# Summing squares on TensorE alone instead of adding their tiles on VectorE and GpSimd first

## What was changed

The adds of squared tiles on VectorE (9 pairs, for the second norm, the third and the final one) and on GpSimd (4 pairs, for the SSD groups) are dropped. TensorE sums all four squared tiles of a group instead, accumulating in PSUM: where one matmul with the ones stood, four stand (for the final norm eight narrow ones where two stood). In the side stream of TensorE the SSD sums stand two quarters earlier in their group; S5 begins after 4 quarters instead of 6, so that all of its steps on TensorE come two quarters earlier, and the first SSD group waits for 10 quarters instead of 8 after them.

```diff
--- before.py
+++ after.py
@@ -524,13 +524,6 @@
                 if k >= 2:
                     pool.wait_ge(sem("s5_out"), k - 1)
                 pool.dma_start(tab[:, k % 2], rot_kept[k]).then_inc(sem(f"rot_in{k % 2}"), 16)
-
-            parts = E[0][:, :, :].rearrange("p a b -> p (a b)").rearrange("p (a b) -> p a b", a=4)
-            for i in range(GROUPS):
-                pool.wait_ge(sem("y_squares"), i + 1)
-                tt(parts[:, 0:2, :], parts[:, 0:2, :], parts[:, 2:4, :], ALU.add)
-                pool.tensor_tensor(parts[:, 0, :], parts[:, 0, :], parts[:, 1, :], ALU.add
-                                   ).then_inc(sem("y_squares_summed"), 1)
 
             pool.wait_ge(sem("x_saved"), 16)
             pool.wait_ge(sem("merged"), 4)
@@ -1063,12 +1056,6 @@
                 dve.wait_ge(psum_free(1), r.q + 4)
                 gains(ph, 3)
 
-            def add_squares(k, n):
-
-                dve.wait_ge(sem("squares"), squares_of(k, n + 1))
-                link(dve.tensor_tensor(sq[:, 0:2, :], sq[:, 0:2, :], sq[:, 2:4, :], ALU.add))
-                dve.tensor_tensor(sq[:, 0, :], sq[:, 0, :], sq[:, 1, :], ALU.add).then_inc(sem("squares_summed"), 1)
-
             later = []
 
             def taps(i, g, part):
@@ -1174,8 +1161,6 @@
                                 if later:
                                     later.pop()()
                                 next(side, None)
-                                if ph.norm is not None and s == 2 and 2 * i + g > 0:
-                                    add_squares(ph.norm, 2 * i + g - 1)
                                 if ph.wide and gg == 1 and s == 1:
                                     add_kept(ph, 2 * i, 1)
                         if g == 1:
@@ -1733,16 +1718,16 @@
             def sum_group(k, n):
 
                 if n < 3:
-                    pe.wait_ge(sem("squares_summed"), 3 * (k - 1) + n + 1)
-                for j in range(4 if n == 3 else 1):
+                    pe.wait_ge(sem("squares"), squares_of(k, n + 1))
+                for j in range(4):
                     if n == 3:
                         pe.wait_ge(sem("squares"), squares_of(k, 4 + j))
                     if k < 3:
-                        ins = mm(pe, mps[:, 2, 0:S], ones[:, :], sq[:, j, :], n == 0, n + j == 6)
+                        ins = mm(pe, mps[:, 2, 0:S], ones[:, :], sq[:, j, :], n + j == 0, n + j == 6)
                     else:
                         for c in range(2):
                             ins = mm(pe, mps[:, 2, c:c + 1], sq[:, j, P * c:P * c + P], ones[:, 0:1],
-                                     n + c == 0, n + j == 6)
+                                     n + j + c == 0, n + j == 6)
                 if n == 3:
                     ins.then_inc(sem("sum_squares"), 1)
 
@@ -1991,7 +1976,7 @@
                             yield
 
                     b_t, c_t = bc[:, i, :], bc[:, GROUPS + i, :]
-                    yield from quarters_of_gates(2 if i else 8)
+                    yield from quarters_of_gates(2 if i else 10)
                     if i == 0:
                         pe.wait_ge(sem("xbc_ready"), 6)
                         pe.wait_ge(sem("s5_y"), UT)
@@ -2036,11 +2021,13 @@
                             at_ = S * (j % 2) + P * c
                             ins = pe.transpose(mps[:, j // 2, at_:at_ + P], ytok[:, c, P * j:P * j + P], ident[:, :])
                     ins.then_inc(sem("y_features"), 1)
-                    yield from quarters_of_gates(8)
-                    pe.wait_ge(sem("y_squares_summed"), one)
+                    yield from quarters_of_gates(6)
+                    pe.wait_ge(sem("y_squares"), one)
                     sq = E[0][:, :, :].rearrange("p a b -> p (a b)")
-                    mm(pe, mps[:, 2, 0:S], ones[:, :], sq[:, 0:S], True, True).then_inc(sem("y_sums"), 1)
-                    yield from quarters_of_gates(2)
+                    for j in range(4):
+                        ins = mm(pe, mps[:, 2, 0:S], ones[:, :], sq[:, S * j:S * j + S], j == 0, j == 3)
+                    ins.then_inc(sem("y_sums"), 1)
+                    yield from quarters_of_gates(4)
 
             def s5_bu(k):
                 if k == 0:
@@ -2062,7 +2049,7 @@
 
             def s5():
 
-                for _ in range(6):
+                for _ in range(4):
                     yield
                 s5_bu(0)
                 for k in range(UT):
```

## The program it belongs to

```python
def rms_norm(x, g):
    y = x * rsqrt(mean(x * x, axis=-1) + EPS)
    return y * g

x = x + 0.5 * g1 * swiglu(mod(rms(x)))                # FFN 1
P = mod(rms(x)) @ W_in                                # z, xBC, dt, u, gate_A, gate_B
A = (ssd(conv(xBC), dt) * silu(z), RMSNorm per group of 512 channels) @ W_A
B = glu(gelu(s5(u)))                                  # diagonal complex scan, 8 steps of 128 channels here
x = x + g2 * ((sigmoid(gate_A) * A + sigmoid(gate_B) * B) @ W_o)
x = x + 0.5 * g3 * swiglu(mod(rms(x)))                # FFN 2
out = rms_norm(x)
```

## The kernel as it stood

| | |
|---|---|
| median of 3 runs | 2481.75 us (2480.38 to 2482.97) |
| the profiled execution: time, span | 2482.97 us, 2481.2 us |
| TensorE busy (PE) | 2390.2 us, 96% of the span |
| VectorE busy (DVE) | 1756.5 us, 71% |
| ScalarE busy (ACT) | 1052.4 us, 42% |
| GpSimd busy (POOL) | 240.4 us, 10% |
| chain that ended last, by engine | PE 78%, DVE 13%, DMA 4%, issue 2%, ACT 1% |

### Profiler output for the unedited kernel

How to read it: one execution, slowest core, us unless ns; L and a number is a source line. 1 busy time by engine, 2 the same in 40 slices (tenths; PEclk the granted TensorE clock), 3 DMA queues, 4 the chain that set the end, 5 groups by cost and what they waited for, 6 DMA issues and landing times.

```text
span 2481.2 us, 38155 instructions
## 1 busy us (share of the span) xinstructions
PE 2390.2 (96%) x15476; PEld 2137.0 (86%) x15476; DVE 1756.5 (71%) x2078; ACT 1052.4 (42%) x1132; POOL 240.4 (10%) x265
## 2 busy tenths in 40 slices
PE   6899999999999999999999999999999999999998
PEld 3488799887899999989899999999788888888987
DVE  3476877778778877988877686787877465444564
ACT  3244343333343454444445444334443454444444
POOL 1421313142133000000000000000000000000000
PEclk8999999999999999999999999999999999999999
DMA  9987877878877865555565466788678556555653
GB/s 359 386 277 244 294 262 256 293 267 293 279 253 261 311 242 189 175 184 179 177 226 182 153 206 226 248 307 285 223 271 306 167 191 200 193 189 179 195 180 114
DMA packets 296992, 584.60 MB, mean 236 GB/s; under 512 B 10324, under 2 KB 35412, under 8 KB 295316
## 3 DMA queue, kind: packets, MB, share of 16 engines
q1 hardware_dynamic: 291408, 559.98, 66.0%
q0 software_dynamic: 4144, 22.28, 2.5%
q10 hardware_dynamic: 1300, 0.35, 0.1%
HBM read 569.98 MB, written 12.58 MB: 235 GB/s over the span
## 4 chain that ended last, share of the span: by engine, by line
PE 78%; DVE 13%; DMA 4%; issue 2%; ACT 1%; ACTq 0%; POOL 0%; SPq 0%; DVEq 0%
PE gps L310 73%; DVE wlo L959 6%; PE mps L310 4%; DMA pre<-in_w_ada_dram 3%; DVE acc L977 2%; ACT whi L549 1%; DVE t L1541 1%; PE mps L1839 1%; DVE xz L1084 1%; DVE xw L1229 0%; DMA raw<-in_w_ada_dram 0%; DVE wr L1552 0%; DVE wi L1547 0%; DVE t L1548 0%; DVE wr L1543 0%
## 5 line engine op out<-in xcount | busy, mean ns | idle before, releaser
L959 DVE TENSOR_TENSOR wlo<-raw,whi 128x1024 fp32r<-128x1024 f32 x800 | 990.2, 1279 | 510.4 <-ACT whi L549 508.3
L549 ACT ACTIVATE whi<-raw 128x1024 fp32r<-128x1024 f32 x800 | 803.3, 1052 | 1201.5 <-PE gps L310 1156.3
L310 PE MATMUL gps<-whi,hs 128*128 128x512 f32 (+1 forms) x2816 | 875.7, 388 | 14.5 <-DVE wlo L959 9.9
L310 PEld LDWEIGHTS gps<-whi,hs 128*128 128x128 f32 x2816 | 529.3, 189 | 138.9 <-issue 22.7
L310 PE MATMUL gps<-hs,whi 128*128 128x256 f32 x3072 | 570.4, 288 | 25.4 <-DVE wlo L959 20.8
L310 PE MATMUL gps<-wlo,hs 128*128 128x512 f32 (+1 forms) x1408 | 542.9, 386 | 0.0
L310 PEld LDWEIGHTS gps<-hs,whi 128*128 128x128 f32 x3072 | 485.9, 195 | 36.4 <-DVE wlo L959 23.5
L310 PE MATMUL gps<-ffs,whi 128*128 128x256 f32 (+1 forms) x2064 | 493.2, 322 | 7.8 <-DVE wlo L959 7.8
L310 PE MATMUL gps<-hs,wlo 128*128 128x256 f32 x1536 | 438.3, 285 | 0.0
L310 PE MATMUL gps<-ffs,wlo 128*128 128x256 f32 x1376 | 387.1, 281 | 0.0
L310 PEld LDWEIGHTS gps<-ffs,whi 128*128 128x128 f32 x2064 | 344.8, 191 | 40.4 <-DVE wlo L959 9.8
(11 more groups left out here) (280 smaller groups left out, 1433.0 us busy)
## 6 DMA issues: line engine op xcount, KB each, us to landing
raw<-in_w_ffn_in_dram SPq DMA_DIRECT2D x160, 1024.0 KB
raw<-in_w_ada_dram SPq DMA_DIRECT2D x112, 1024.0 KB
raw<-in_w_in_dram SPq DMA_DIRECT2D x80, 1024.0 KB
raw<-in_w_ffn_out_dram SPq DMA_DIRECT2D x56, 1024.0 KB
pre<-in_w_ada_dram SPq DMA_DIRECT2D x32, 1024.0 KB, 14.4
raw<-in_w_ffn_out_dram SPq DMA_DIRECT2D x40, 768.0 KB
raw<-in_w_b_glu_dram SPq DMA_DIRECT2D x32, 512.0 KB
raw<-in_w_a_proj_dram SPq DMA_DIRECT2D x16, 1024.0 KB
```

Source lines behind the costliest of these rows:

```text
L310: return pe.matmul(out, lhsT, rhs, start=start, stop=stop, skip_group_check=True)
L549: act.activation(whi[:, mpos % SPLIT, h, :], raw[:, pos % RING, h, :], ACT.Copy).then_inc(hi_ready, 1)
L959: ins = dve.tensor_tensor(wlo[:, mpos % SPLIT, h, :], raw[:, pos % RING, h, :], whi[:, mpos % SPLIT, h, :].bitcast(F32), ALU.subtract)
```

## Measured

Slower: a run takes 0.58% more time than it did.

The changed kernel took 2497.26 us (median of 5 runs, 2492.14 to 2499.51) against 2481.75 us before (2480.00 to 2482.97): 15.5 us more by these medians. The ratio, 1.0058 with a 95% interval of 1.0047 to 1.0069, goes by all 15 executions of the changed kernel on record (2491.34 to 2499.51 us, median 2496.28, so 14.5 us more). The time is slower, as forecast, but 1.3 us above the forecast range of 2481.5 to 2496.

What follows compares the result with a forecast made beforehand. TensorE, 96% busy, was taken to bound nearly all touched stretches: 16.0 us of added sums, about 10.7 after what is given back, less 3 for the S5 shift, from 2481.75 to 2489.5 us, range 2481.5 to 2496.

Steps and rivals of the forecast that it cites:

- the price of the sums: Added TensorE sums: 0.43 us a tile for second norm, third norm and SSD groups; with the final norm 16.0 us together.
- the term: Final norm: its three groups go from 0.34 to 4 x 0.34 us on TensorE, 3.1 us added.
- The second norm: Near 800 us VectorE is the limit; TensorE's 4.2 us of waits for low parts there should vanish.
- The SSD sums: Four SSD groups: 12 more tiles on TensorE add 5.2 us; the 1.1 us of waits for GpSimd's adds go.
- The earlier S5 steps: S5 on TensorE two quarters earlier: VectorE's 1.96 us wait shortens, TensorE waits longer at one step; gain of 3 us.
- The way to the other side: Later S5 stretch: all 12.5 us of TensorE's waits for low parts go, ending at 2480 us, no slower than before.

## Looking back

### Why the prediction was right in direction and wrong in size

The main cause of the 15.5 us is the added work on TensorE. With all squares summed on TensorE and S5 where it was, the kernel took 2495.62 us, 14.2 us more than before. TensorE is busy 96% of the time, and the adds that were taken away from VectorE and GpSimd had mostly run beside it.

- **What bounds the kernel, and the price of the sums.** The forecast took TensorE as the limit and the sums at 0.43 us a tile (float32, two instructions), 16.0 us in all. That held at the third norm: 1.73 us a group instead of 0.43, three groups, +3.9 us. At the final norm the term was too small: 3.1 us forecast, by taking four times the 0.34 us of one tile's narrow sums (four instructions), and 4.0 measured, since a group of sixteen took 1.68 us, so 0.45 us for each further four. Why the first four are cheaper was not measured. With this term as measured the added sums are 17.0 us. (The Trainium skill, in the note that opens the page "Perfetto Trace Analysis", calls matmul busy time a bad metric for judging how close a kernel is to its roofline, because matmuls are pipelined. This trace agrees that records overlap: the two of one tile's sum span 0.59 us where the chain gives them 0.43.)
- **The second norm.** The forecast said that the added sums there are paid by waits for VectorE's low parts, 4.2 us. Half of that came: the waits fell to 2.0 us, and the stretch became 0.1 to 0.7 us longer where 3.9 us were added. At the first group the added 1.3 us stand inside a wait for a low part that comes no earlier (2.99 us before, 1.70 after). At the second group VectorE's adds had been in the chain, and without them the wait of 1.20 us went. Another 0.9 us is the clock: from the first group to the second took 39.2 us before, with a granted clock of 0.83 behind the first wait, and 38.3 with 1.00, with the sums on TensorE and also with the two quarters alone, where VectorE still adds.
- **The SSD sums.** The forecast gave back the 1.1 us in which TensorE had waited for GpSimd's adds. They did not go: the sums also stand two quarters earlier, and TensorE waits 1.1 us for ScalarE's squares instead. What did go is 2.1 us of waits for low parts (2.5 to 0.4). Of 5.2 us added, 3.0 remained in the trace with S5 in its old place. In the changed kernel the stretch grew by 1.5 us only, as the drop of the clock that costs 1.5 us near its start before is absent there.
- **The earlier S5 steps: the step that failed most.** The forecast put a gain of 3 us on them. Alone, in the kernel before, they cost 4.7 us (2486.08 against 2481.41 us), and with the sums on TensorE they cost 0.6 to 1.6 us (2496.23 and 2497.26 against 2495.62). It had seen both sides, VectorE waiting 1.96 us at the start of a step (the row names no releaser, but TensorE's products end 0.1 us before) and TensorE waiting 0.23 us for the end of a scan, but weighed them by the first. In the last four of the eight steps the scans ended about 1 us ahead of TensorE's next products, and in the second 0.2 us after them; two quarters of a slab are 2.9 us of TensorE's work. One quarter cuts VectorE's wait from 1.96 to 0.52 us; the second can give it no more than that. So TensorE in the changed kernel waits for scan ends 9.3 us where it had waited 0.2, more than the 5.3 us by which its waits for low parts fell. With two quarters alone it is 8.0 against 5.3, so 2.7 of the 4.7 us; the rest goes with TensorE's clock, as the two executions of that kernel with the highest mean clock (0.991) took 2480.90 and 2481.51 us and the two with the lowest (0.984) 2488.30 and 2488.65. How much of the price the waits make and how much the clock behind them was not separated.
- **The way to the other side** was that the earlier S5 steps free all 12.5 us of waits for low parts in the later S5 stretch. They did not: 8.3 us were left with two quarters and 7.8 with one. But a smaller shift does gain: with one quarter the kernel before took 2476.22 us, 5.2 us less, as TensorE then waits only 1.9 us for scan ends, in two places. The changed kernel with one quarter took 2488.77 us, 7.5 us less than with two.

Together, 10.7 us were forecast for the sums (16.0 added, 5.3 given back) and 14.2 measured by medians, and -3 us for the shift against +4.7 alone. One thing stays open: the sums and the shift do not simply add. Both together are 14.5 to 15.5 us above before (2496.23 and 2497.26 us), not 18.9. Executions of one kernel also spread, those of the changed kernel by 8.2 us, those of the kernel before by 3.6 us on one chip and by 8.6 on another (2477.04 to 2485.61), and one thing that differs between executions is TensorE's clock: after a wait of 2.9 us at the same S5 step it fell to a mean of 0.83 in two traces of the changed kernel and stayed at 1.00 in the one of the two quarters alone, and the drop took 1.6 us more over the next stretch. How much of the missing 3.4 to 4.4 us that makes was not measured. (The Trainium skill, page "TensorE: Matmul & The Clock Gate", section "HAM oscillation — how this bites in real kernels", tells of a kernel in which waits between bursts of matmuls bring the clock down to half. The two traces of the changed kernel agree; in the third the clock stayed up behind the same wait.)

### What to carry to other kernels

When one engine is busy 96% of the time, price everything that is moved onto it in full, and give back only the waits that the trace puts on the engine being relieved, in that stretch: of 17 us added (13 groups at 1.3 us each), 14.2 showed. A change of place in an interleaved program is a change of its own and is measured apart from the arithmetic; compare the distance of the two engines at each hand-over (here VectorE waited 1.96 us for TensorE, and at five of eight steps its scans ended 0 to 1 us ahead of TensorE) with the size of the step (1.4 us a quarter), since a step too far turns one engine's wait into the other's. When a change of place fails, half of it is worth a run before the idea is dropped.

### What was not expected of the hardware

The same wait of 2.9 us at the same S5 step, before the same matmuls, was followed by a mean granted clock of 0.83 in both traces of the changed kernel and of 1.00 in that of the two quarters alone; 16 matmul instructions behind it took 1.95, 1.89 and 1.05 us. A wait can so cost 1.6 us beyond its own length, or nothing. Behind the 1.5 us that TensorE waited there with one quarter, with and without the sums, the clock stayed at 1.00. Whether the difference between the kernels or chance decides at 2.9 us is not shown.
